# Own projections of a hybrid attention layer: value-step stores moved behind two weight loads, and the value steps ahead of the angle tables on VectorE

## Chip, cores and metric

The kernel runs on the 8 cores of one Trainium2 chip. All cores run the same program on their own share of the data; there is no exchange between them. The metric is the device time, in microseconds, of the slowest core.

## The reference

One layer: an adaptive norm of x, one wide projection, two attention branches over the same tokens (stick-breaking attention, and latent attention with rotary keys), each multiplied by a gate, one output projection and a gated residual. Sequence 2048, width 1024, 8 heads in each branch, all in float32. What matters for the change is the projection and the stick-breaking branch:

```
ada = silu(c) @ w_ada + b_ada
shift, scale, gate = split(ada, 3)
h = rms_norm(x, norm_w) * (1 + scale) + shift
q_sb, k_sb, v_sb, g_sb, c_q, c_kv, k_rope, g_mla = split(h @ w_in)
...
log_keep = where(strict, log_sigmoid(-z), 0)
after = cumsum(log_keep, reverse=True) - log_keep
w = where(strict, exp(log_sigmoid(z) + after), 0)
o_sb = (w @ v_sb) * silu(g_sb)
...
ang = positions[..., None] * inv_freq      # tables of cos and sin for the rotary keys
...
return x + gate * (concat(o_sb, o_mla) @ w_out)
```

The kernel does not multiply the weights w with the values. It multiplies the running products of what is kept with the differences of neighbouring value rows. These differences are the value steps: row n of the values subtracted from row n - 1.

## The kernel before

Each core projects keys, values and latents of all 2048 tokens itself, and owns every eighth token as a query. The program is a row of stages with a barrier between them. `project_sb` makes keys, values and latents of all tokens; `project_own` makes queries, gates and the query latent of the core's own 256 tokens; `attend_sb` is the stick-breaking attention; `latent_projections` and `attend_mla` are the other branch and the output. Each engine has its own list of instructions, written out by hand in its block of the stage (`sp` for SyncE, `pool` for GpSimd, `act`, `dve` and `pe`), and waits on semaphores. A wait stops everything behind it in that engine's list. Nearly all DMAs are issued by SyncE.

Matmuls are made in three passes of split operands: each weight tile is copied to a rounded high part, and a low part holds the rest.

**The stage of the change, project_own.** It works through 12 weight blocks (`NF = 3 * PAIRS`) of 1024 x 128, loop variable `f`: 4 for the queries, 4 and 4 for the two gates. For one block:

- SyncE loads `ow_raw` (512 KB). There are 4 buffers (`SLOTS`). The first two weights are loaded late in the stage before; the third and fourth at the start of this one (L799); the fifth to the twelfth in the loop at L821, each behind a wait for `s_f >= f - SLOTS + 1`, that is for TensorE's block that used the buffer.
- ScalarE copies it to the high part (`weights(f)`, L859); GpSimd (for the first block VectorE) subtracts to get the low part (L838, L969).
- TensorE makes 24 matmuls (L1020 to L1022). Before block f it also waits for VectorE's eviction of block f - 3.
- ScalarE and VectorE evict the result (`evict(f)`, L867 and L901 for queries, L872 and L906 for gates).

ScalarE's list is: weights 0 to 3, then for each f: evict f, weights f + 4, and after f = 1 the high part of the query latent's weight `cq_raw` (L891), after f = 2 the sines of the angle tables (L887).

Beside that the stage does some smaller things:

- *Value steps.* `value_step` (L272) subtracts two tiles in SBUF: the values of tile n in `v_out`, and the same rows shifted by one, `v_prev`, which SyncE read back from HBM (`load_previous`, L260). The result goes to HBM (`store_steps`, L266, which waits for the step). 14 of the 16 tiles are done in the stage before; the last two (n = 14, 15) fall into this one. The next stage reads all steps back as `vs` (L831).
- *Angle tables.* `angles()` on VectorE (L932 to L948) makes the arguments of the sines from two small inputs, `posi` and `freq` (L802, L803): 13 instructions on 128 x 288 elements or fewer and two on `kr`.
- *Gate sums.* `gate(k)` adds up the third part of the adaptive norm from 8 gate weights `ada_g` (512 KB each, 3 buffers), one after each block from the third on. The load of gate weight k is issued by `load_gate(k)` (L816), directly behind the load of projection weight k + 4. From the fourth on it waits for the sum that used its buffer. The second one waits for both stores of value steps to have landed, since its buffer lies over `v_out`:

```
def load_gate(k):
    if k == 1:
        for i in range(2):
            sp.wait_ge(s_dv_st[i], 16 * (NB // 2))
    reached(sp, s_acc, k + 1 - GATE_SLOTS)
    sp.dma_start(mem.ada_g[k % GATE_SLOTS][:], t["w_gate"][k])
```

When all gate sums are done, TensorE adds them over the partitions (L1029), SyncE issues the loads of `vs`, and the next stage starts.

Of the kernel before, what the change touches and what calls it, by code (L numbers as in the profile page):

```python
# [22 lines left out]
P = 128  # L23
# [3 lines left out]
NB = S // P  # L27
# [18 lines left out]
TPC = CH // P  # L46
# [5 lines left out]
SLOTS = 4  # L52
# [35 lines left out]
def reached(eng, sem, count):  # L88

    if count > 0:  # L90
        eng.wait_ge(sem, count)
# [159 lines left out]
def load_previous(sp, mem, n, v_dram, s_v_st, s_prev, s_dv):  # L251

    sp.wait_ge(s_v_st[n % 2], 16 * (n // 2 + 1))
    if n > 0:
        sp.wait_ge(s_v_st[(n - 1) % 2], 16 * ((n - 1) // 2 + 1))
    reached(sp, s_dv, n - 1)
    if n == 0:
        sp.dma_start(mem.v_prev[0][1:P, :], v_dram[0:P - 1, :]).then_inc(s_prev[0], 16)
    else:
        sp.dma_start(mem.v_prev[n % 2][:], v_dram[n * P - 1:(n + 1) * P - 1, :]).then_inc(s_prev[n % 2], 16)  # L260


def store_steps(sp, mem, n, dv_dram, s_dv, s_dv_st):

    sp.wait_ge(s_dv, n + 1)
    sp.dma_start(dv_dram[n], mem.v_out[n % 2][:]).then_inc(s_dv_st[n % 2], 16)  # L266


def value_step(nc, dve, mem, n, s_prev, s_dv):

    dve.wait_ge(s_prev[n % 2], 16 * (n // 2 + 1))
    nc.vector.tensor_tensor(mem.v_out[n % 2][:], mem.v_prev[n % 2][:], mem.v_out[n % 2][:], ALU.subtract).then_inc(s_dv, 1)  # L272
# [497 lines left out]
def project_own(nc, mem, t, v_dram, dv_dram, kr_dram, s_v_st, s_prev, s_dv, s_dv_st, s_c_st, s_kr_st, s_own_w, s_v):  # L770
# [6 lines left out]
    with ExitStack() as ctx:  # L777
# [8 lines left out]
        s_acc, s_ada, s_gate, s_pos, s_gk = m.sem("acc"), m.sem("ada"), m.sem("gate"), m.sem("pos"), m.sem("gk")  # L786
# [7 lines left out]
        @block.sync  # L794
        def _(sp):
            for i in range(2):
                sp.wait_ge(s_c_st[i], 16 * (NB // 2))
            for f in range(OWN_EARLY, SLOTS):
                sp.dma_start(mem.ow_raw[f][:], t["w_own"][f]).then_inc(s_w[f], 16)  # L799
            for n in range(NB - TPC, NB):  # L800
                load_previous(sp, mem, n, v_dram, s_v_st, s_prev, s_dv)
            sp.dma_start(mem.posi[:], t["pos"]).then_inc(s_pos, 16)  # L802
            sp.dma_start(mem.freq[:], t["inv_freq"].partition_broadcast(P)).then_inc(s_pos, 16)  # L803
            sp.dma_start(mem.gain_q[:], t["q_lora_norm"].partition_broadcast(P)).then_inc(s_gain, 16)
            sp.dma_start(mem.gk_own[:], t["k_head_norm"].partition_broadcast(P)).then_inc(s_gk, 16)
            sp.dma_start(mem.cq_raw[:], t["w_cq"]).then_inc(s_cqw, 16)

            for n in range(NB - TPC, NB):
                store_steps(sp, mem, n, dv_dram, s_dv, s_dv_st)

            def load_gate(k):
                if k == 1:
# [3 lines that stand above are left out]
                sp.dma_start(mem.ada_g[k % GATE_SLOTS][:], t["w_gate"][k]).then_inc(s_gate_w[k % GATE_SLOTS], 16)  # L816

            for f in range(SLOTS, NF):

                sp.wait_ge(s_f, f - SLOTS + 1)  # L820
                sp.dma_start(mem.ow_raw[f % SLOTS][:], t["w_own"][f]).then_inc(s_w[f % SLOTS], 16)  # L821
                load_gate(f - SLOTS)

            sp.wait_ge(s_krot, 1)
            sp.dma_start(kr_dram, mem.ka[:]).then_inc(s_kr_st, 16)
            sp.wait_ge(s_kr_st, 16)
            sp.wait_ge(s_acc, KD)

            for part in reversed(range(VALUE_PARTS)):
                tiles = slice(part * PART, (part + 1) * PART)  # L830
                sp.dma_start(mem.vs[:, tiles, :], dv_dram[tiles].rearrange("n p d -> p n d")).then_inc(s_v[part], 16)  # L831
# [62 lines left out]
        def _(dve):  # L894
            def evict(f):
                dve.wait_ge(s_one, f + 1)
                if f < PAIRS:
                    for e in range(2):
                        part = slice(e * HD, (e + 1) * HD)
                        for half in range(2):  # L900
                            ins = nc.vector.tensor_tensor(mem.q_lo[half * HD:(half + 1) * HD, 2 * f + e, :],  # L901
                                                          pf[f % 4][part, 0:OWN], mem.q_hi[part, 2 * f + e, :].bitcast(F32),
                                                          ALU.subtract)
                    ins.then_inc(s_two, 1)
                else:
                    nc.vector.tensor_tensor(mem.gate[:, f - PAIRS, :], pf[f % 4][:, 0:OWN], mem.sg[f % 2][:],  # L906
                                            ALU.mult).then_inc(s_two, 1)
# [14 lines left out]
            def then(ins):  # L922

                steps[0] += 1
                ins.then_inc(s_table, 1)
                dve.wait_ge(s_table, steps[0])

            def angles():

                dve.wait_ge(s_pos, 32)  # L930
                ang, whole, over, cang = (x[:] for x in (mem.ang, mem.whole, mem.over, mem.cang))
                then(nc.vector.tensor_copy(mem.pos[:], mem.posi[:]))  # L932
                then(nc.vector.tensor_tensor(ang, mem.pos[:].unsqueeze(2).broadcast_to([P, NT, HALF]),
                                             mem.freq[:].unsqueeze(1).broadcast_to([P, NT, HALF]), ALU.mult))
                then(nc.vector.tensor_scalar(whole, ang, 1.0 / TWO_PI, None, ALU.mult))
                then(nc.vector.tensor_scalar(whole, whole, ROUNDER, None, ALU.add))
                then(nc.vector.tensor_scalar(whole, whole, -ROUNDER, None, ALU.add))
                for part in (TP1, TP2, TP3):
                    then(nc.vector.scalar_tensor_tensor(out=ang, in0=whole, scalar=-part, in1=ang, op0=ALU.mult, op1=ALU.add))
                then(nc.vector.tensor_scalar(cang, ang, float(np.pi / 2), None, ALU.add))  # L940
                then(nc.vector.tensor_scalar(over, cang, float(np.pi), -TWO_PI, ALU.is_gt, ALU.mult))
                then(nc.vector.tensor_tensor(cang, cang, over, ALU.add))
                nc.vector.tensor_scalar(ang, ang, PI_BELOW, -PI_BELOW, ALU.min, ALU.max).then_inc(s_clip, 1)
                nc.vector.tensor_scalar(cang, cang, PI_BELOW, -PI_BELOW, ALU.min, ALU.max).then_inc(s_clip, 1)

                nc.vector.tensor_tensor(mem.kb[:], mem.kr[:], mem.kr[:], ALU.mult).then_inc(s_ssr, 1)
                dve.wait_ge(s_ssr, 1)
                nc.vector.tensor_reduce(mem.ssr[:], mem.kb[:], AX.X, ALU.add).then_inc(s_ssr, 1)  # L948
# [18 lines left out]

            dve.wait_ge(s_wh, 1)
            nc.vector.tensor_tensor(mem.ow_lo[0][:], mem.ow_raw[0][:], mem.ow_hi[0][:].bitcast(F32), ALU.subtract).then_inc(s_wl0, 1)  # L969
            angles()  # L970
            for f in range(NF):
                evict(f)
                if f == 0:
                    for n in range(NB - TPC, NB):
                        value_step(nc, dve, mem, n, s_prev, s_dv)
                if f == MASK_AT:
                    dve.wait_ge(s_ramp, 1)
                    nc.vector.tensor_copy(mem.rampf[:], mem.ramp[:]).then_inc(s_ramp, 1)
                    dve.wait_ge(s_ramp, 2)
                    nc.vector.tensor_scalar(mem.mask[:], mem.rampf[:], mem.lane[:], None, ALU.is_ge).then_inc(s_ramp, 1)  # L980
                if f == 1:
                    dve.wait_ge(s_cqh, 1)
                    nc.vector.tensor_tensor(mem.cq_lo[:], mem.cq_raw[:], mem.cq_hi[:].bitcast(F32), ALU.subtract).then_inc(s_cql, 1)
                if f == ROTATED_AT:
                    rotated()
                if f == NF - 2:

                    dve.wait_ge(s_gain, 16)
                    dve.wait_ge(s_rstd, 1)
                    for n in range(OT):  # L990
                        nc.vector.scalar_tensor_tensor(out=mem.cq[:, n, :], in0=pc[n][:, 0:QR],
                                                       scalar=mem.rstd[:, NB + n:NB + n + 1], in1=mem.gain_q[:],
                                                       op0=ALU.mult, op1=ALU.mult).then_inc(s_cq, 1)
                if 0 <= f - GATE_AT < KD:
                    gate(f - GATE_AT)
# [948 lines left out]
```

## Time and profile before

| what | value |
|---|---|
| time, median of 3 runs | 667.88 us (667.75 to 668.54) |
| the profiled execution's own time | 663.33 us |
| its span on the slowest core, core 1 | 661.6 us |
| spans of the eight cores | 650.1 to 661.6 us |
| TensorE matmuls busy | 575.6 us (87%) |
| VectorE busy | 394.4 us (60%) |
| ScalarE busy | 283.7 us (43%) |
| GpSimd busy | 156.4 us (24%) |

The span goes from the first to the last instruction of a core; the program's own time is a little longer. Times in the rows are microseconds from the start of the span. PE is TensorE, DVE is VectorE, ACT is ScalarE, POOL is GpSimd and SP is SyncE; SPq is SyncE's DMA queue. A busy share is a mean over stages that are limited by different things, so the stage of the change is read by itself: on core 1 it lies between about 291 and 366 us.

### The profile page before, as it was taken

The numbers are of one execution on the slowest core, as the hardware profiler recorded it, in microseconds if no ns is written. First come the engines' busy times: TensorE is split into PE (matmuls) and PEld (weight loads), VectorE is DVE, ScalarE is ACT, GpSimd is POOL, SyncE is SP. The second block draws the span as 40 slices with busy tenths as digits, with TensorE's granted clock in tenths as the row PEclk, the third lists the DMA queues.
The fourth block names the chain that finished last, engine by engine and source line by source line (L and its number), as shares of the span: only waits on it lengthen the run. The fifth ranks groups of instructions, "written<-read, shape, count | busy, mean of one in ns | idle before, by whom it ended". The sixth has DMA issues, their size and how long they took to land. (4 is left out here: it accounts for less than half of the span.)

```text
span 661.6 us, 10044 instructions; the slowest of 8 cores (650.1 to 661.6 us)
## 1 busy us (share of the span) xinstructions
PE 575.6 (87%) x3740; PEld 528.6 (80%) x3740; DVE 394.4 (60%) x689; ACT 283.7 (43%) x646; POOL 156.4 (24%) x195
## 2 busy tenths in 40 slices
PE   0597899999999999966488799998699998989886
PEld 0597897989999898956488598887588877988886
DVE  1787853728364453716397477775543328889993
ACT  2224632322332332312542256664545557766740
POOL 1000122313030422412364000000123564443400
PEclk9999799999999999989689699999899999999999
DMA  7998062635435262535744940030503302121111
GB/s 218 315 324 299 22 195 68 216 107 165 135 136 175 80 223 71 194 106 177 248 132 172 273 110 1 1 136 0 150 1 65 64 0 80 42 80 40 41 41 65
DMA packets 36241, 82.21 MB, mean 124 GB/s; under 512 B 4305, under 2 KB 15825, under 8 KB 33504
## 3 DMA queue, kind: packets, MB, share of 16 engines
q1 hardware_dynamic: 36160, 81.53, 39.3%
q8 instruction: 30, 0.49, 0.3%
q14 instruction: 19, 0.16, 0.1%
q10 hardware_dynamic: 32, 0.03, 0.0%
HBM read 65.56 MB, written 13.89 MB: 120 GB/s over the span
## 5 line engine op out<-in xcount | busy, mean ns | idle before, releaser
L658 PE MATMUL ps_pk<-h_hi,w_hi 128*128 128x256 f32 x224 | 64.7, 289 | 2.0 <-DVE kk L524 2.0
L659 PE MATMUL ps_pk<-h_lo,w_hi 128*128 128x256 f32 x224 | 64.0, 286 | 0.0
L660 PE MATMUL ps_pk<-h_hi,w_lo 128*128 128x256 f32 x224 | 64.0, 285 | 0.0
L524 DVE TENSOR_TENSOR kk<-ps_pk,kk 64x256 fp32r<-64x256 f32 x64 | 27.1, 423 | 61.8 <-ACT kk L451 60.8
L1130 DVE TENSOR_TENSOR_SCAN prod<-kept,prod,mask 128x512 f32<-128x512 f32 x32 | 40.5, 1279 | 18.8 <-ACT kept L1088 17.7
L1020 PE MATMUL po_pf<-h_hi,ow_hi 128*128 128x256 f32 x96 | 30.4, 317 | 23.2 <-POOL ow_lo L838 17.6
L1800 PE MATMUL am_z<-qn,km 96*128 96x256 f32 (+7 forms) x256 | 45.8, 308 | 4.1 <-DVE osb L1731 2.5
L1646 ACT ACTIVATE zs<-am_z,rk 128x224 f32<-128x224 f32 (+7 forms) x128 | 40.9, 384 | 19.5 <-PE am_z L1800 19.1
L1814 PE MATMUL am_po<-e,vm 128*128 128x256 f32 (+15 forms) x256 | 44.8, 303 | 1.9 <-ACT e L1653 1.9
L1196 PE MATMUL as_po<-wt,vs 128*128 128x32 f32 (+15 forms) x256 | 45.6, 303 | 0.0
L658 PEld LDWEIGHTS ps_pk<-h_hi,w_hi 128*128 128x128 f32 x224 | 43.6, 195 | 2.5 <-DVE kk L524 2.2
L667 PE MATMUL ps_pv<-w_hi,h_hi 128*128 128x512 f32 x112 | 44.3, 395 | 0.0
L669 PE MATMUL ps_pv<-w_lo,h_hi 128*128 128x512 f32 x112 | 43.8, 391 | 0.0
L668 PE MATMUL ps_pv<-w_hi,h_lo 128*128 128x512 f32 x112 | 43.7, 391 | 0.0
L659 PEld LDWEIGHTS ps_pk<-h_lo,w_hi 128*128 128x128 f32 x224 | 43.6, 194 | 0.2
L660 PEld LDWEIGHTS ps_pk<-h_hi,w_lo 128*128 128x128 f32 x224 | 43.5, 194 | 0.0
L1800 PEld LDWEIGHTS am_z<-qn,km 96*128 96x128 f32 x256 | 38.4, 191 | 6.2 <-DVE osb L1731 3.2
L1020 PEld LDWEIGHTS po_pf<-h_hi,ow_hi 128*128 128x128 f32 x96 | 21.0, 219 | 24.5 <-POOL ow_lo L838 18.4
L1814 PEld LDWEIGHTS am_po<-e,vm 128*128 128x128 f32 x256 | 37.7, 191 | 3.2 <-issue 1.5
L1196 PEld LDWEIGHTS as_po<-wt,vs 128*128 128x128 f32 x256 | 39.4, 198 | 1.0
L408 POOL TENSOR_TENSOR h_lo<-h,h_hi 128x2048 fp32r<-128x2048 f32 x7 | 32.3, 4621 | 32.6 <-ACT h_hi L440 32.6
L1619 POOL TENSOR_TENSOR zs<-zs,stairs 128x64 f32<-128x64 f32 x64 | 28.5, 445 | 48.6 <-ACT zs L1646 48.6
(256 smaller groups left out, 1639.4 us busy)
## 6 DMA issues: line engine op xcount, KB each, us to landing
xt<-in_x_tok SPq DMA_DIRECT2D x16, 512.0 KB, 7.3
ada_w<-in_w_mod SPq DMA_DIRECT2D x8, 1024.0 KB, 22.3
h<-in_xT SPq DMA_DIRECT2D x8, 1024.0 KB, 7.3
ow_raw<-in_w_own SPq DMA_DIRECT2D x12, 512.0 KB, 6.1
w_raw<-in_w_sb SPq DMA_DIRECT2D x8, 512.0 KB, 22.1
v_dram<-v_out SPq DMA_DIRECT2D x16, 256.0 KB, 2.6
c_dram<-c_out SPq DMA_DIRECT2D x16, 256.0 KB, 5.4
dv_dram<-v_out SPq DMA_DIRECT2D x16, 256.0 KB, 2.6
```

Of the source, the lines that this page charges most:

```text
L658: nc.tensor.matmul(out, mem.w_hi[:, k, cols], hh[:, k, :], start=(k == 0), stop=False)
L659: nc.tensor.matmul(out, mem.w_hi[:, k, cols], hl[:, k, :], start=False, stop=False)
L660: mm = nc.tensor.matmul(out, mem.w_lo[:, k, cols], hh[:, k, :], start=False, stop=(k == KD - 1))
L667: nc.tensor.matmul(out, mem.h_hi[b][:, k, cols], w_hi[:, k, part], start=(k == 0), stop=False)
L668: nc.tensor.matmul(out, mem.h_lo[b][:, k, cols], w_hi[:, k, part], start=False, stop=False)
L669: mm = nc.tensor.matmul(out, mem.h_hi[b][:, k, cols], w_lo[:, k, part], start=False, stop=(k == KD - 1))
L1020: nc.tensor.matmul(out, wh[:, k, :], xo_hi[:, k, :], start=(k == 0), stop=False)
L1130: nc.vector.tensor_tensor_scan(prod[:, a:b][:, ::-1], mem.kept[n % KEEPS][:, ::-1], mask[:, ::-1], 1.0 if newest else prod[:, b:b + 1], AL ...
L1196: mm = nc.tensor.matmul(po[h % 2][:, cols], mem.vs[:, j, h // 2 * P:(h // 2 + 1) * P], mem.wt[n % RING][:, e, cols], start=False, stop=(i ...
L1646: ins = nc.scalar.activation(mem.zs[h % 2][i][:, e, :], z[place["scores", n] % BANKS][:, e, 2 * STEP * i:], ACT.Copy, scale=mem.rk[:, 2 * ...
L1800: mm = nc.tensor.matmul(out_cols, mem.km[0:QK, h, keys], mem.qn[0:QK, h, lo:], start=True, stop=True)
L1814: mm = nc.tensor.matmul(po[h % 2][:, STEP * j:OWN], stationary, mem.e[i][:, e, STEP * e:], start=(j == 0), stop=(j == NB - 1))
```

## The change

Two lists are written in another order; no instruction is added, removed or altered.

On SyncE, the two small inputs of the angle tables are loaded ahead of the two last `v_prev` tiles instead of behind them. The stores of the two last value steps stood ahead of the whole loop over the weights f = 4 to 11. They now stand inside it, behind the load of the sixth weight (f = 5 = SLOTS + 1) and ahead of `load_gate(1)`.

On VectorE, `angles()` stood ahead of the loop over f. It now stands inside it, behind the eviction of block 0 and the two value steps.

```diff
--- before.py
+++ after.py
@@ -797,16 +797,13 @@
                 sp.wait_ge(s_c_st[i], 16 * (NB // 2))
             for f in range(OWN_EARLY, SLOTS):
                 sp.dma_start(mem.ow_raw[f][:], t["w_own"][f]).then_inc(s_w[f], 16)
+            sp.dma_start(mem.posi[:], t["pos"]).then_inc(s_pos, 16)
+            sp.dma_start(mem.freq[:], t["inv_freq"].partition_broadcast(P)).then_inc(s_pos, 16)
             for n in range(NB - TPC, NB):
                 load_previous(sp, mem, n, v_dram, s_v_st, s_prev, s_dv)
-            sp.dma_start(mem.posi[:], t["pos"]).then_inc(s_pos, 16)
-            sp.dma_start(mem.freq[:], t["inv_freq"].partition_broadcast(P)).then_inc(s_pos, 16)
             sp.dma_start(mem.gain_q[:], t["q_lora_norm"].partition_broadcast(P)).then_inc(s_gain, 16)
             sp.dma_start(mem.gk_own[:], t["k_head_norm"].partition_broadcast(P)).then_inc(s_gk, 16)
             sp.dma_start(mem.cq_raw[:], t["w_cq"]).then_inc(s_cqw, 16)
-
-            for n in range(NB - TPC, NB):
-                store_steps(sp, mem, n, dv_dram, s_dv, s_dv_st)
 
             def load_gate(k):
                 if k == 1:
@@ -819,6 +816,9 @@
 
                 sp.wait_ge(s_f, f - SLOTS + 1)
                 sp.dma_start(mem.ow_raw[f % SLOTS][:], t["w_own"][f]).then_inc(s_w[f % SLOTS], 16)
+                if f == SLOTS + 1:
+                    for n in range(NB - TPC, NB):
+                        store_steps(sp, mem, n, dv_dram, s_dv, s_dv_st)
                 load_gate(f - SLOTS)
 
             sp.wait_ge(s_krot, 1)
@@ -967,12 +967,12 @@
 
             dve.wait_ge(s_wh, 1)
             nc.vector.tensor_tensor(mem.ow_lo[0][:], mem.ow_raw[0][:], mem.ow_hi[0][:].bitcast(F32), ALU.subtract).then_inc(s_wl0, 1)
-            angles()
             for f in range(NF):
                 evict(f)
                 if f == 0:
                     for n in range(NB - TPC, NB):
                         value_step(nc, dve, mem, n, s_prev, s_dv)
+                    angles()
                 if f == MASK_AT:
                     dve.wait_ge(s_ramp, 1)
                     nc.vector.tensor_copy(mem.rampf[:], mem.ramp[:]).then_inc(s_ramp, 1)
```

VectorE's list at the start of the stage, behind the low part of the first weight (L969). q_lo is the eviction of block 0, v_out0 and v_out1 are the value steps; pos, ang and whole begin the angle tables:

```order
 L969 TENSOR_TENSOR ow_lo0_90<-ow_raw0_86,ow_hi0_94 128x1024
+L901 TENSOR_TENSOR q_lo_103<-po_pf0,q_hi_102 64x256 x4
+L272 TENSOR_TENSOR v_out0_61<-v_prev0_63,v_out0_61 128x512
+L272 TENSOR_TENSOR v_out1_62<-v_prev1_64,v_out1_62 128x512
 L932 CAST pos_230<-posi_229 128x18
 L933 TENSOR_TENSOR ang_129<-pos_230,freq_231 128x288
```

The eviction of block 0 and the two steps moved from behind the 15 instructions of the tables to ahead of them.

SyncE's list from the load of the query latent's weight on, before. ow_raw0 to ow_raw3 are here the fifth to the eighth weight, ada_g0 to ada_g2 the first three gate weights, dv_dram the stores of the steps:

```order
L806 DMA cq_raw_98<-in_w_cq 128x3072
L266 DMA dv_dram<-v_out0_61 128x512
L266 DMA dv_dram<-v_out1_62 128x512
L821 DMA ow_raw0_86<-in_w_own 128x1024
L816 DMA ada_g0_126<-in_w_gate 128x1024
L821 DMA ow_raw1_87<-in_w_own 128x1024
L816 DMA ada_g1_127<-in_w_gate 128x1024
L821 DMA ow_raw2_88<-in_w_own 128x1024
```

And the same stretch now:

```order
L806 DMA cq_raw_98<-in_w_cq 128x3072
L818 DMA ow_raw0_86<-in_w_own 128x1024
L813 DMA ada_g0_126<-in_w_gate 128x1024
L818 DMA ow_raw1_87<-in_w_own 128x1024
L266 DMA dv_dram<-v_out0_61 128x512
L266 DMA dv_dram<-v_out1_62 128x512
L813 DMA ada_g1_127<-in_w_gate 128x1024
L818 DMA ow_raw2_88<-in_w_own 128x1024
```

Two projection weights and one gate weight moved past the two stores; the second gate weight, which waits for the stores, still stands behind them, and so does everything after it.

## Rows read from the trace of the kernel before

**Rows 1.** Timeline of TensorE; start us, length us, line, operation [idle before <- releaser]

```profile
308.62 0.28 PE L1022 MATMUL po_pf<-h_hi,ow_lo 128*128 128x256 f32 x1
323.15 0.58 PE L1020 MATMUL po_pf<-h_hi,ow_hi 128*128 128x256 f32 x1 [14.25 <-POOL ow_lo L838]
...
333.02 0.39 PE L1020 MATMUL po_pf<-h_hi,ow_hi 128*128 128x256 f32 x1 [2.03 <-POOL ow_lo L838]
...
354.84 0.39 PE L1020 MATMUL po_pf<-h_hi,ow_hi 128*128 128x256 f32 x1 [0.24 <-POOL ow_lo L838]
...
363.09 1.95 PE L1029 MATMUL po_pa<-ones,acc_g 128*128 128x1 f32 x16 [0.87 <-DVE acc_g L917]
```

**Rows 2.** List of waits, 290 to 366 us; in total us, times, longest

```profile
ACT ow_hi L859 <- DMA ow_raw<-in_w_own: 36.6, 8, 17.0
...
PE po_pf L1020 <- POOL ow_lo L838: 17.6, 4, 14.3
```

**Rows 3.** Timeline of ScalarE

```profile
301.07 1.53 ACT L867 ACTIVATE q_hi<-po_pf 64x256 fp32r<-64x256 f32 x4
319.62 1.06 ACT L859 ACTIVATE ow_hi<-ow_raw 128x1024 fp32r<-128x1024 f32 x1 [17.02 <-DMA ow_raw<-in_w_own]
...
323.65 1.06 ACT L859 ACTIVATE ow_hi<-ow_raw 128x1024 fp32r<-128x1024 f32 x1 [1.40 <-DMA ow_raw<-in_w_own]
...
328.96 1.06 ACT L859 ACTIVATE ow_hi<-ow_raw 128x1024 fp32r<-128x1024 f32 x1
...
339.38 1.07 ACT L859 ACTIVATE ow_hi<-ow_raw 128x1024 fp32r<-128x1024 f32 x1 [2.91 <-DMA ow_raw<-in_w_own]
...
355.00 1.06 ACT L859 ACTIVATE ow_hi<-ow_raw 128x1024 fp32r<-128x1024 f32 x1 [1.48 <-DMA ow_raw<-in_w_own]
```

**Rows 4.** Timeline of SyncE, the DMA issues

```profile
298.52 0.45 SPq L806 DMA_DIRECT2D cq_raw<-in_w_cq  x1
313.19 0.93 SPq L266 DMA_DIRECT2D dv_dram<-v_out  x2
314.16 0.46 SPq L821 DMA_DIRECT2D ow_raw<-in_w_own  x1
...
316.51 0.33 SPq L816 DMA_DIRECT2D ada_g<-in_w_gate  x1
...
318.09 0.73 SPq L821 DMA_DIRECT2D ow_raw<-in_w_own  x1
333.55 0.33 SPq L816 DMA_DIRECT2D ada_g<-in_w_gate  x1
...
348.50 0.33 SPq L816 DMA_DIRECT2D ada_g<-in_w_gate  x1
```

**Rows 5.** Timeline of VectorE

```profile
302.66 2.07 DVE L932 CAST pos<-posi 128x18 f32<-128x18 int32 x1 [7.86 <-DMA freq<-in_inv_freq]
...
310.72 1.72 DVE L901 TENSOR_TENSOR q_lo<-po_pf,q_hi 64x256 fp32r<-64x256 f32 x4
312.46 1.29 DVE L272 TENSOR_TENSOR v_out<-v_prev,v_out 128x512 f32<-128x512 f32 x2
...
332.55 0.97 DVE L914 TENSOR_SCALAR acc_g<-ada_g,csil 128x1024 f32<-128x1024 f32 x1
```

**Rows 6.** DMA issues of short stretches (298, 314, 318 us): count, KB, us to landing

```profile
cq_raw<-in_w_cq SPq DMA_DIRECT2D x1, 1536.0 KB, 10.2
...
dv_dram<-v_out SPq DMA_DIRECT2D x1, 256.0 KB, 2.7
...
ow_raw<-in_w_own SPq DMA_DIRECT2D x1, 512.0 KB, 11.2
```

**Rows 7.** Timeline of GpSimd

```profile
299.93 4.76 POOL L838 TENSOR_TENSOR ow_lo<-ow_raw,ow_hi 128x1024 fp32r<-128x1024 f32 x2 [2.90 <-ACT ow_hi L859]
```

**Rows 8.** Windows: us, busy of PE PEld DVE ACT POOL, PEclk, DMA, GB/s

```profile
334.00:336.00 2.00, 2.00 (x12) 2.00 (x12) 1.93 (x5) 1.98 (x2) 1.15 (x1) 0.54 0.79 197
```

**Rows 9.** Cores: span and mean granted clock

```profile
core 3: 660.7 us, clock 0.959
```

## The prediction

> **What bounds the kernel now.** I read the timeline of TensorE through the own projections first, because the page's chain of waits reaches back only into the last stage and says nothing of this one. The reader is to see a hole: the fourth weight block's matmuls end at 308.6 to 308.9 and the fifth block's begin at 323.15, after 14.25 us of idle time released by GpSimd's low part of the fifth weight [rows 1]. The list of waits says the same from the other side: of 17.6 us that TensorE waits for GpSimd, 14.3 are that one wait, and ScalarE waits 36.6 us in all for weights to arrive, the longest 17.0 [rows 2]. ScalarE's timeline gives the place: it takes the fifth weight at 319.62, the moment it lands [rows 3]. SyncE's timeline gives the reason: its queue issues the query-latent weight (cq_raw) at 298.52, then nothing until 313.19, when it stores two value steps; only behind them stands the fifth weight's load, at 314.16 [rows 4]. And VectorE's timeline says why the stores come so late: the angle tables run from 302.66 to 310.7 (they begin when the last of their small inputs lands), then the first eviction, then the two value steps at 312.46, done at 313.75 [rows 5]. So at this place the kernel is bound by a queue order, not by an engine or by bandwidth. Between 298.97 and 313.19 the only thing in SyncE's way is the wait for VectorE.
>
> **The change part by part.** All times are on the profiled execution's axis; the slowest core, core 1, spans 661.6 us of its 663.33. The median of the runs shown is 667.88, so it lies 4.55 us (0.7%) above; I carry the difference in microseconds over unchanged.
>
> *Fifth weight.* Its load now stands right behind cq_raw. Its one wait is for TensorE's first block, which ended by 301.07, since ScalarE evicts it then without idling [rows 3]. So it is issued at about 301, not 314.16: 13 us earlier. It does not land 13 us earlier, because cq_raw (1.5 MB), issued at 298.52, lands 10.2 us later, at 308.7 [rows 6], and the new load is queued behind it. In the backlog after 314 the fifth weight landed at 319.62 [rows 3] and the eighth, issued at 318.09 [rows 4], 11.2 us later at 329.3 [rows 6]: six 512 KB transfers in 9.7 us, 1.62 us each. That puts the fifth weight at 308.7 + 1.6 = 310.3. If the transfers shared the queue instead, its own old latency (314.16 to 319.62, 5.5 us) would give 306.6; I take 310.3, the value from the same queue under load. The first gate weight follows at 311.9 and the sixth projection weight at 313.6.
>
> *Value steps first on VectorE.* Eviction of block 0 starts when ScalarE's part ends at 302.6, takes 1.72 us, and the two steps take 1.29: done at 305.6 [rows 3, 5]. GpSimd's two passes run until 304.69 [rows 7], and the cast at 302.66 took 2.07 us, ending with them [rows 5], so the first step may be held 0.4 us: 306.0. The previous rows that the steps read are loaded behind the two small angle inputs now. Before, all four transfers stood in the queue ahead of that 302.66; if they come 1.7 us later it costs nothing, as VectorE gets there only at 304.3.
>
> *Stores of the steps.* They are ready at 306, instead of 313.19, but they stand in the queue behind cq_raw, the fifth weight, a gate weight and the sixth weight. With nothing ahead, a store landed 2.7 us after its issue [rows 6]; behind the backlog it is 313.6 + 1.6 (two of 256 KB) = 315.2. This decides the size of the gain, since the second gate weight (its load was issued at 316.51 [rows 4]) waits for both stores to have landed, because it overwrites their buffer, and behind that wait stands the seventh weight. Bounds from the nearest rows: 308.7 (issue plus 2.7) and 317.7 (306.5 plus the 11.2 of the deepest backlog). I take 315.2, because the three loads ahead are certain to be there. The Trainium skill, "DMA: Bandwidth & Descriptors", section "Queues, rings and completion order", says that one issuing engine's transfers use the same rings, that descriptors are consumed in ring order and that a semaphore increment lands only after every earlier write of that DMA engine. That rule speaks against this order of stores: by it the time is the forecast's, and without it that of the first rival below.
>
> *Seventh weight.* A gate load and the weight behind it land together 5.8 us after the gate load's issue (333.55 to ScalarE's start at 339.38), in another instance 6.5 (348.50 to 355.00) [rows 3, 4]. So it arrives at 315.25 + 5.8 = 321.1. ScalarE would be ready sooner: it takes the sixth weight at 313.6 and needs 5.31 us from there to the seventh without idle time (323.65 to 328.96) [rows 3], so 318.9. The seventh weight is thus taken at 321.1, against 328.96: 7.9 us earlier.
>
> *From there on* every step follows the seventh weight as before. TensorE starts its block 4.06 us later (328.96 to 333.02) and then has only small waits, 0.24 at 354.84; the stage ends with the gate's sums at 363.09 [rows 1], which follow the gate loads, which follow VectorE's sums (SyncE's load at 333.55 is released by the sum at 332.55) [rows 4, 5]. Nothing in this chain waits for a time of its own, and the next stage's loads are issued behind its end.
>
> *Angle tables second.* They took 8.06 us from 302.66 to the first eviction at 310.72 [rows 5], 2.07 of it the held cast; starting at 306.0 they end by 314.1, and the second eviction by 315.8. Who waits: TensorE's sixth block, which needs that eviction and starts behind the fifth, that is at 310.3 + 3.5 (319.62 to 323.15) = 313.8 and some 5 us more, 318.9 (the two blocks last 7.84 us together, from 323.15 to 2.03 before 333.02, the first longer because it starts at the low clock). So 3 us of cover; if it were gone, the excess would delay that block alone, and 2 us more would be hidden in the wait for the seventh weight. ScalarE's sines come only after that weight, 7 us later.
>
> Sum: 663.33 - 7.9 = 655.4 for the profiled execution, 667.88 - 7.9 = **660.0** for the median.
>
> **The rivals.**
> 1. *The stores are not held.* If they land within a few us of 306, the seventh weight is there before 318.9 and ScalarE's own work sets the pace: 10.1 us gained, 657.8. For it: 2.7 us in an empty queue [rows 6]. Against it: the 11.2 us of a load in a full one.
> 2. *TensorE's clock takes part of it back.* The gaps before the fifth and the seventh block remain. After the 2.03 us gap at 333 the granted clock of 334 to 336 was 0.54 on average [rows 8], so nearly all of it at the lower of the two levels (1.2 and 2.4 GHz). The seventh block would start at 321.1 + 4.06 = 325.2 and the sixth end at 313.8 + 7.84 = 321.7, a gap of 3.5 us, so a longer stretch at 1.2 GHz is possible; each 2 us at that level loses about 0.9, and TensorE has only that 0.24 to spare. Two such stretches, or a store that lands at 317.7 (seventh weight at 324.2, 4.8 gained), give 661.8 to 663.1.
> 3. *No change that can be told.* The time is that of the slowest core, and core 3, at 660.7 [rows 9], is only 0.9 us below core 1. If one of the slow cores keeps its time, for example because its transfers collide with those of the others, 667.0. Against it: the same order of code stands on every core.
> 4. *Slower: the store's wait in the middle of the weight queue.* SyncE stops at the stores with the gate loads and all weights from the seventh on behind it. If the previous rows arrive so late that the stores land after 323.1 (328.96 less 5.8 and a little), the seventh weight is later than before, and each us costs one; with stores at 325, 669.8. It needs another 8 us beyond 315.2, and the deepest backlog of the stage leaves it at 317.7.
> That the change does not do what it says can be left out: the order of instructions shows the load ahead of the stores and the steps ahead of the tables.
>
> **How the numbers follow.** Forecast 0.52, rival 1 0.13, rival 2 0.24, rival 3 0.06, rival 4 0.05. The range goes from 657.8 less the spread of the runs shown (0.8) to 663.1 plus it: 657.0 to 663.9, which leaves out rivals 3 and 4 and a little of the tails. A measurement of this kernel tells about 0.2% (1.3 us) from no change; faster 0.89 (forecast, rivals 1 and 2), same 0.06, slower 0.05.
>
> **What would show it.** Right: TensorE's gap before the fifth block about 5 us instead of 14.25; fifth weight taken near 310, seventh near 321, with ScalarE idle before it for 2 us; steps done by 306 and SyncE's second gate load near 315; the stage's last sums near 355. Wrong in size: a seventh weight at 319 or earlier (rival 1), or one at 321 with TensorE at the low clock long after it (rival 2). Wrong altogether: SyncE's second gate load behind 323, or a stage that ends 8 us earlier on core 1 and a total that does not follow.

## The result and the profile after

The changed kernel takes **662.13 us** (median of 10 runs, 659.83 to 698.55) beside 667.82 us of the kernel before on the same chip (10 runs); the ratio is 0.9912, 95% interval 0.9894 to 0.993, which is 5.9 us less (4.7 to 7.1). The profiled execution took 660.62 us and spans 658.9, again on core 1. In many runs on these chips some cores ran at a lower mean clock (0.80 to 0.93 instead of the usual 0.95 to 0.97); the ratios leave out the runs that this made longer, so some experiments below have none and all are read by the length of the stage as well, and the last column of the table leaves such cores out.

ScalarE's timeline after, in the own projections (start, length, line, operation, idle before and releaser), answers [rows 3]:

```profile
303.46 1.53 ACT L867 ACTIVATE q_hi<-po_pf 64x256 fp32r<-64x256 f32 x4
313.71 1.06 ACT L859 ACTIVATE ow_hi<-ow_raw 128x1024 fp32r<-128x1024 f32 x1 [8.72 <-DMA ow_raw<-in_w_own]
...
316.37 1.06 ACT L859 ACTIVATE ow_hi<-ow_raw 128x1024 fp32r<-128x1024 f32 x1
...
324.92 1.06 ACT L859 ACTIVATE ow_hi<-ow_raw 128x1024 fp32r<-128x1024 f32 x1 [3.27 <-DMA ow_raw<-in_w_own]
```

The three weights taken here are the fifth, sixth and seventh. The wait for the fifth went from 17.02 to 8.72 us, and the seventh comes at 324.92 instead of 328.96. In this execution the stage starts later on core 1 (its first weight load at 295.03 instead of 293.41; nothing ahead of it was changed), so within the stage the seventh weight moved from 35.55 to 29.89 us.

SyncE's timeline after answers [rows 4]; the last row is the first load of the next stage:

```profile
295.03 0.81 SPq L799 DMA_DIRECT2D ow_raw<-in_w_own  x2
...
299.19 1.11 SPq L806 DMA_DIRECT2D cq_raw<-in_w_cq  x1
301.69 0.33 SPq L818 DMA_DIRECT2D ow_raw<-in_w_own  x1
...
304.56 0.33 SPq L818 DMA_DIRECT2D ow_raw<-in_w_own  x1
307.63 0.95 SPq L266 DMA_DIRECT2D dv_dram<-v_out  x2
317.55 0.33 SPq L813 DMA_DIRECT2D ada_g<-in_w_gate  x1
317.92 0.43 SPq L818 DMA_DIRECT2D ow_raw<-in_w_own  x1
...
358.64 1.38 SPq L831 DMA_DIRECT2D vs<-dv_dram  x2
```

The hole of 14 us behind `cq_raw` is gone, and a new one of 9 us stands behind the stores, from 308.6 to 317.55: SyncE waits there for the stores to land before it may load the second gate weight, and the seventh projection weight stands behind it. Three DMA issues of the same list (count, KB, us to landing; compare [rows 6]) show why:

```profile
cq_raw<-in_w_cq SPq DMA_DIRECT2D x1, 1536.0 KB, 13.1
...
dv_dram<-v_out SPq DMA_DIRECT2D x1, 256.0 KB, 9.2
...
ow_raw<-in_w_own SPq DMA_DIRECT2D x1, 512.0 KB, 7.0
```

A store of 256 KB that landed after 2.7 us before now takes 9.2. VectorE's timeline shows that the steps themselves are early and that the tables are covered (compare [rows 5]):

```profile
305.02 1.73 DVE L901 TENSOR_TENSOR q_lo<-po_pf,q_hi 64x256 fp32r<-64x256 f32 x4 [8.61 <-ACT q_hi L867]
306.79 1.42 DVE L272 TENSOR_TENSOR v_out<-v_prev,v_out 128x512 f32<-128x512 f32 x2
308.13 0.17 DVE L932 CAST pos<-posi 128x18 f32<-128x18 int32 x1
...
316.38 1.73 DVE L901 TENSOR_TENSOR q_lo<-po_pf,q_hi 64x256 fp32r<-64x256 f32 x4 [2.02 <-ACT q_hi L867]
```

The second eviction waits for ScalarE, not for the tables. TensorE's timeline (the starts of the fifth block, the seventh and a late one) and the list of waits of 290 to 362 us answer [rows 1, 2]:

```profile
317.25 0.58 PE L1020 MATMUL po_pf<-h_hi,ow_hi 128*128 128x256 f32 x1 [6.49 <-POOL ow_lo L838]
...
328.45 0.58 PE L1020 MATMUL po_pf<-h_hi,ow_hi 128*128 128x256 f32 x1 [3.27 <-POOL ow_lo L838]
...
350.35 0.39 PE L1020 MATMUL po_pf<-h_hi,ow_hi 128*128 128x256 f32 x1 [0.32 <-POOL ow_lo L838]
```

```profile
ACT ow_hi L859 <- DMA ow_raw<-in_w_own: 31.1, 7, 8.7
...
PE po_pf L1020 <- POOL ow_lo L838: 11.4, 5, 6.5
```

TensorE's gap ahead of the fifth block fell from 14.25 to 6.49 us, and the one ahead of the seventh block rose from 2.03 to 3.27.

One core of one execution is a weak witness here, so the same points were read from the timelines of all eight cores. The table gives their means in us from the stage's first weight load (L799) on the same core; "end" is the next stage's first load. In the last column a number in brackets says how many cores it is the mean of where it is not eight. Two profiled executions stand for each of four kernels; the experiments come below.

| kernel | fifth taken | stores issued | stores landed | seventh landed | seventh taken | end | end less seventh taken | end, cores at the usual clock |
|---|---|---|---|---|---|---|---|---|
| before | 24.7 | 19.0 | 22.0 | 31.0 | 33.3 | 66.9 | 33.6 | 66.9 |
| before, again | 24.8 | 18.8 | 22.2 | 31.7 | 33.5 | 67.3 | 33.7 | 67.7 (4) |
| **after** | 17.9 | 11.2 | 22.0 | 27.8 | 27.8 | 61.5 | 33.7 | 61.5 |
| after, again | 18.3 | 11.1 | 22.1 | 28.4 | 28.4 | 62.3 | 33.9 | none |
| SyncE's order alone | 18.2 | 19.5 | 23.7 | 28.7 | 28.7 | 62.4 | 33.7 | 62.7 (6) |
| VectorE's order alone | 19.3 | 11.7 | 17.6 | 26.4 | 27.8 | 61.1 | 33.3 | 61.2 (6) |
| VectorE's order alone, again | 19.6 | 11.4 | 17.6 | 26.4 | 27.8 | 61.4 | 33.7 | 61.4 |
| seventh weight ahead of the second gate | 18.2 | 11.4 | 22.5 | 24.0 | 26.6 | 60.3 | 33.7 | 59.9 (6) |
| stores on ScalarE's queue | 19.1 | 11.4 | 21.0 | 26.5 | 27.5 | 61.3 | 33.8 | 61.3 |
| latent weight behind the fifth | 12.7 | 11.6 | 21.3 | 27.1 | 27.1 | 61.0 | 33.8 | 60.2 (6) |
| weights first | 12.2 | 11.5 | 20.6 | 22.2 | 23.7 | 58.2 | 34.5 | 57.7 (6) |
| weights first, again | 12.9 | 11.3 | 21.3 | 22.9 | 24.1 | 57.8 | 33.7 | 57.8 |

Means of the same kernel differ by up to 0.8 us between two executions, so a difference in this table counts from about 1 us on. The stage became 5.4 and 5.0 us shorter (66.9 against 61.5, and 67.3 against 62.3), on every one of the eight cores (by 3.4 to 10.4 us in the first pair), which is about the 5.9 us. And one column hardly moves in any kernel: from the seventh weight to the stage's end it is 33.3 to 33.9 us on the mean, with one exception (34.5; 33.9 without the two cores of that execution at the lower clock). On single cores at the usual clock it lies between 31.8 and 36.8 us, and what sets it was not tried.

### The profile page after: what moved, and what is told of

Its sections match the earlier page's. It is cut to its first block and busy times, and to the rows that moved or that the text cites. A ratio compares the mean times of both kernels' runs of the same rounds, so it can differ in the third digit from the quotient of the medians.

```text
span 658.9 us, 10044 instructions; the slowest of 8 cores (645.8 to 658.9 us)
## 1 busy us (share of the span) xinstructions
PE 577.3 (88%) x3740; PEld 529.6 (80%) x3740; DVE 391.0 (59%) x689; ACT 283.4 (43%) x646; POOL 156.7 (24%) x195
## 5 line engine op out<-in xcount | busy, mean ns | idle before, releaser
L524 DVE TENSOR_TENSOR kk<-ps_pk,kk 64x256 fp32r<-64x256 f32 x64 | 27.1, 423 | 61.8 <-ACT kk L451 60.8
L1130 DVE TENSOR_TENSOR_SCAN prod<-kept,prod,mask 128x512 f32<-128x512 f32 x32 | 40.5, 1279 | 19.5 <-ACT kept L1088 18.5
L1646 ACT ACTIVATE zs<-am_z,rk 128x224 f32<-128x224 f32 (+7 forms) x128 | 40.9, 383 | 19.6 <-PE am_z L1800 19.2
L1020 PE MATMUL po_pf<-h_hi,ow_hi 128*128 128x256 f32 x96 | 30.5, 318 | 17.0 <-POOL ow_lo L838 11.4
L1088 ACT ACTIVATE kept<-as_z 128x512 f32<-128x512 f32 x48 | 27.9, 597 | 26.5 <-PE as_z L1162 25.3
```

The lines of the kernel that those rows point to most:

```text
L1130: nc.vector.tensor_tensor_scan(prod[:, a:b][:, ::-1], mem.kept[n % KEEPS][:, ::-1], mask[:, ::-1], 1.0 if newest else prod[:, b:b + 1], AL ...
L1646: ins = nc.scalar.activation(mem.zs[h % 2][i][:, e, :], z[place["scores", n] % BANKS][:, e, 2 * STEP * i:], ACT.Copy, scale=mem.rk[:, 2 * ...
```

## The experiments

The theory was that of the prediction: the stage ends a fixed time after the seventh weight, the seventh weight comes when the second gate weight's load may be issued, and that is when the stores have landed in a queue that the loads ahead of them fill. Its rivals: TensorE's gap ahead of the fifth block is what was lost; the weights' supply as such is the bound, so that no order helps; the stores would land at once if they had a queue to themselves. The letters in the expectations are shorthand for these and stand there with their numbers.

### SyncE's order alone

After's SyncE list, with the tables back ahead of the steps on VectorE:

```diff
+            angles()
             for f in range(NF):
                 evict(f)
                 if f == 0:
                     for n in range(NB - TPC, NB):
                         value_step(nc, dve, mem, n, s_prev, s_dv)
-                    angles()
```

> SyncE's new order alone; VectorE makes the angle tables first, as before. All times from the stage's first weight load. Theory Q (the stores' landing is set by the queue, so VectorE's order matters little): the steps are done at about 20 us instead of 13, the stores go out into a queue that is nearly empty by then and land at 22 to 23 us, as they do in the change (20.1 to 23.4); seventh weight taken at 25 to 30 us; time 660.5 to 663.5, ratio to before 0.989 to 0.994. Rival V (the gain comes from VectorE's order): stores land at 24 us or later and time is 664.5 to 668, ratio 0.995 to 1.0.

Measured: 662.68 us (12 runs) against 668.8, ratio 0.9927 (0.9882 to 0.9971); stage 62.4. SyncE's timeline of core 1, one of the three cores where the stores were latest:

```profile
291.89 0.81 SPq L799 DMA_DIRECT2D ow_raw<-in_w_own  x2
...
301.23 0.33 SPq L818 DMA_DIRECT2D ow_raw<-in_w_own  x1
314.12 3.13 SPq L266 DMA_DIRECT2D dv_dram<-v_out  x2
319.02 0.33 SPq L813 DMA_DIRECT2D ada_g<-in_w_gate  x1
```

The steps are 8 us later than in after (stores issued at 19.5 instead of 11.2 on the mean), but the stores land at 23.7 instead of 22.0, since the queue ahead of them has been emptied meanwhile. Here core 1 issues them 22.2 us into the stage and SyncE goes on at 27.1, 4.9 us later, where after took 9.9. So of the 8 us that VectorE's order gains, 1.7 reach the landing and about 1 the stage's end. The landing lies between the theory's forecast (22 to 23) and its rival's (24 or later), and behind 24 on those three cores; the time and the ratio are the theory's.

### VectorE's order alone

Before's SyncE list, with the tables behind the steps:

```diff
-            angles()
             for f in range(NF):
                 evict(f)
                 if f == 0:
                     for n in range(NB - TPC, NB):
                         value_step(nc, dve, mem, n, s_prev, s_dv)
+                    angles()
```

> VectorE's new order alone; SyncE's list is that of before, with the stores ahead of the fifth weight. Theory Q: steps done and stores issued at 10 to 13 us instead of 18 to 22, landed at 18 to 20 us behind the query latent's weight (16 to 18), the fifth weight issued at once behind them and landed at 19 to 21; the second gate load is issued at 18 to 20 us, earlier than in the change (20 to 23.5), and the seventh weight is taken at 25 to 28; time 658.5 to 662, ratio 0.986 to 0.992: as fast as the whole change or a little faster. Rival S (the weights must be ahead of the stores): the fifth weight lands 3 us or more behind that of the change, and time is 664 to 668, ratio above 0.994.

> The kernel of the second experiment (VectorE's new order alone) once more, for its time. Theory P: seventh weight taken at 26.5 to 29 us, stage ends at 60 to 62.5 (mean of 8 cores), as in the change, ratio to before 0.987 to 0.994. Rival S (the new order of SyncE is needed): ratio 0.995 or more.

Measured: the first time 672.36 us with no ratio (7 runs); the second 661.6 us (8 runs) against 667.62, ratio 0.9916 (0.9886 to 0.9947): as much as the whole change. The stage is 61.1 and 61.4. SyncE and ScalarE on core 5 of the second, its slowest:

```profile
293.09 0.81 SPq L799 DMA_DIRECT2D ow_raw<-in_w_own  x2
...
305.35 0.93 SPq L266 DMA_DIRECT2D dv_dram<-v_out  x2
306.32 0.46 SPq L821 DMA_DIRECT2D ow_raw<-in_w_own  x1
...
310.26 0.33 SPq L816 DMA_DIRECT2D ada_g<-in_w_gate  x1
```

```profile
311.77 1.06 ACT L859 ACTIVATE ow_hi<-ow_raw 128x1024 fp32r<-128x1024 f32 x1 [9.11 <-DMA ow_raw<-in_w_own]
...
314.76 1.06 ACT L859 ACTIVATE ow_hi<-ow_raw 128x1024 fp32r<-128x1024 f32 x1 [0.36 <-DMA ow_raw<-in_w_own]
...
320.08 1.06 ACT L859 ACTIVATE ow_hi<-ow_raw 128x1024 fp32r<-128x1024 f32 x1
```

The stores stand behind `cq_raw` alone, land 6.2 us after their issue on the mean (SyncE goes on after 4.9 here), and the second gate weight follows at 17.2 us, not at 22.5. The seventh weight is there early, but ScalarE takes it no sooner (no idle time ahead of 320.08): its chain from the fifth weight sets the pace now, and the fifth weight is some 1.4 us later than in after. Stage and ratio are as the theory forecast. Either half of the change alone thus gives nearly all of it. Both clear the same wait out of the same queue, and it can be cleared once.

### The seventh weight ahead of the second gate weight

After, with the second, third and fourth gate weights loaded only behind the eighth projection weight, so that no wait for the stores stands ahead of the seventh:

```diff
-                load_gate(f - SLOTS)
+                if f == 2 * SLOTS - 1:
+                    for k in range(1, SLOTS):
+                        load_gate(k)
+                elif f not in (SLOTS + 1, SLOTS + 2):
+                    load_gate(f - SLOTS)
```

> The change, and the loads of the seventh and eighth weight moved ahead of the second gate load, so that they no longer stand behind the wait for the stores. Theory Q: the seventh weight lands at 23 to 26 us and ScalarE takes it without idle time, about 5.3 us behind the sixth, at 24 to 27.5 instead of 25 to 30; time 657 to 660.5, ratio 0.984 to 0.989. Rival C (what follows is set by TensorE at the low clock or by VectorE's gate sums): time as the change, 661 to 663, ratio 0.990 to 0.993.

Measured: 667.83 us (6 runs) against 668.8, ratio 0.9899 (0.9816 to 0.9982); stage 60.3. The stores land as late as in after (22.5), yet the seventh weight lands at 24.0 instead of 27.8 to 28.4: it was the wait for the stores that held it. Only 1.2 to 2 us of the 4 show in the stage, because ScalarE takes the weight at 26.6, when its own chain from the fifth weight gets there. The landing and the taking are the theory's; the ratio lies at the edge of the rival's span, and its interval holds both.

### The stores on ScalarE's queue

After, with the two stores issued by ScalarE behind its first eviction instead of by SyncE:

```diff
-                if f == SLOTS + 1:
-                    for n in range(NB - TPC, NB):
-                        store_steps(sp, mem, n, dv_dram, s_dv, s_dv_st)
...
                 evict(f)
+                if f == 0:
+                    for n in range(NB - TPC, NB):
+                        act.wait_ge(s_dv, n + 1)
+                        nc.scalar.dma_start(dv_dram[n], mem.v_out[n % 2][:]).then_inc(s_dv_st[n % 2], 16)
```

> The change, with the two stores issued by ScalarE behind its first eviction, so that they don't stand in SyncE's queue. Theory Q: they land 3 to 5 us after their issue (at 14 to 17 us), the second gate load is issued there or as soon as SyncE comes to it, and the seventh weight is there before 26 us and taken about 5.3 us behind the sixth; time 657 to 661, ratio 0.984 to 0.990. Rival E (the DMA engines themselves are the queue): the stores still land at 20 us or later, and time is that of the change, ratio 0.990 to 0.993.

Measured: 671.39 us (6 runs), no ratio; the profiled execution took 658.89 us, and the stage is 61.3. Core 1, the issue and the two stores' way to landing:

```profile
303.66 1.41 ACTq L878 DMA_DIRECT2D dv_dram<-v_out  x2
```

```profile
dv_dram<-v_out ACTq DMA_DIRECT2D x1, 256.0 KB, 10.0
...
dv_dram<-v_out ACTq DMA_DIRECT2D x1, 256.0 KB, 11.3
```

And the DMA queues of 308 to 310.5 us there (packets, MB, share of 16 engines), q10 being ScalarE's and q1 SyncE's:

```profile
q1 hardware_dynamic: 156, 0.62, 68.1%
q10 hardware_dynamic: 148, 0.28, 28.6%
```

With a queue to themselves the stores still land 10.0 and 11.3 us after their issue on core 1 (the first of them 6.7 to 8.2 us after it on the other cores), and on the mean both have landed at 21.0 us instead of 22.0. So the theory's forecast of 14 to 17 us failed, and its rival's of 20 or later came. In the stretches before, q10 moved nothing until 307, and then the two queues shared the DMA engines, in these 2.5 us 148 packets of one to 156 of the other. What holds the stores is, but for 1 us, not their place in SyncE's list but the DMA engines, which the loads issued ahead keep busy until about 313. The Trainium skill, "DMA: Bandwidth & Descriptors", section "Issuing engines are not separate DMA queues", says that transfers of different issuing engines run on the same 16 DMA engines and interleave; the two rows agree.

### The query latent's weight behind the fifth weight

After, with `cq_raw` loaded behind the fifth weight instead of ahead of it:

```diff
-            sp.dma_start(mem.cq_raw[:], t["w_cq"]).then_inc(s_cqw, 16)
...
                 sp.dma_start(mem.ow_raw[f % SLOTS][:], t["w_own"][f]).then_inc(s_w[f % SLOTS], 16)
+                if f == SLOTS:
+                    sp.dma_start(mem.cq_raw[:], t["w_cq"]).then_inc(s_cqw, 16)
```

> The change, with the query latent's weight (1.5 MB) loaded behind the fifth weight instead of ahead of it. Times from the stage's first weight load; the stage ends where SyncE loads the steps back (means over 8 cores: before 66.9, change 61.5). Theory P (the stage's end is the seventh weight's taking plus 33.6 us, whatever comes before it): the fifth weight lands at 12.5 to 14.5 us instead of 15.7 to 19.3 and TensorE's gap before its block shrinks to 2 us or less, but the second gate load and the seventh weight stay where they are (27 to 30), so the stage ends at 60.5 to 63 and the time is that of the change (ratio to before 0.988 to 0.995). Rival G (TensorE's gap is the loss): the 4 us of the smaller gap show in the stage's end, 57 to 59, and the ratio is 0.981 to 0.987.

Measured: 669.58 us (7 runs) against 675.67, ratio 0.9846 (0.9765 to 0.9926, too wide to tell from after); stage 61.0. TensorE's timeline on core 1, the starts of the fifth, sixth and seventh block:

```profile
305.54 0.39 PE L1021 MATMUL po_pf<-h_hi,ow_hi 128*128 128x256 f32 x1 [0.39 <-POOL ow_lo L839]
...
312.62 0.38 PE L1021 MATMUL po_pf<-h_hi,ow_hi 128*128 128x256 f32 x1 [3.95 <-POOL ow_lo L839]
...
319.16 0.39 PE L1021 MATMUL po_pf<-h_hi,ow_hi 128*128 128x256 f32 x1 [1.91 <-POOL ow_lo L839]
```

The fifth weight is taken 5.2 us earlier than in after (12.7 instead of 17.9) and TensorE's gap ahead of its block is all but gone (0.39), but the seventh weight comes only 0.7 to 1.3 us earlier and the stage is 0.5 to 1.3 us shorter. On the mean of the eight cores that gap was 12.6 us in before, 6.5 in after and 1.1 here. So what after had left of the gap was not worth its length: closed alone, it opens again behind the next blocks. The stage is in the span that the theory forecast; the ratio is in the rival's, but its interval covers both.

### All weights first

After, with `cq_raw` and the stores behind the sixth weight, and the first four gate weights behind the eighth. It joins the ideas of the two edits above that move weights:

```diff
-            sp.dma_start(mem.cq_raw[:], t["w_cq"]).then_inc(s_cqw, 16)
...
                 if f == SLOTS + 1:
+                    sp.dma_start(mem.cq_raw[:], t["w_cq"]).then_inc(s_cqw, 16)
                     for n in range(NB - TPC, NB):
                         store_steps(sp, mem, n, dv_dram, s_dv, s_dv_st)
-                load_gate(f - SLOTS)
+                if f == 2 * SLOTS - 1:
+                    for k in range(SLOTS):
+                        load_gate(k)
+                elif f >= 2 * SLOTS:
+                    load_gate(f - SLOTS)
```

> The change, with SyncE's list written as fifth weight, sixth weight, query latent's weight, stores, seventh weight, eighth weight, then the first three gate loads; VectorE as in the change. Theory P: fifth weight at 12.5 to 14.5, sixth at 14 to 17, query latent's weight at 18.5 to 21 (its high part stands in ScalarE's list between the sixth and the seventh weight), seventh landed at 21.5 to 24 and taken at 24 to 26 instead of 25 to 30; stage ends at 57.5 to 60, 2 to 4 us before the change, ratio to before 0.981 to 0.988. Rival D (the gate loads, now last, hold VectorE's sums and with them the weights from the ninth on): stage ends at 61 or later, ratio 0.989 or more.

> The kernel of the sixth experiment (fifth and sixth weight, query latent's weight, stores, seventh and eighth weight, then gate loads) once more, for its time. Theory P: stage ends at 57 to 59.5 us (mean of 8 cores), 3 to 4 before the change, so the ratio to before is 0.982 to 0.988. Rival D (what is won in the stage is lost in the stages behind it): the stage ends as early, and the ratio is 0.989 or more.

Measured: the first time 666.5 us with no ratio (7 runs, lowest 654.68); the second **657.52** us (6 runs) against 667.62, ratio 0.9852 (0.9821 to 0.9884). The stage is 58.2 and 57.8 us long, on the mean 9.1 shorter than before's two and 3.9 shorter than after's. ScalarE's timeline on core 4 of the second, whose stage starts at 292.83:

```profile
306.42 1.06 ACT L863 ACTIVATE ow_hi<-ow_raw 128x1024 fp32r<-128x1024 f32 x1 [3.88 <-DMA ow_raw<-in_w_own]
...
309.07 1.06 ACT L863 ACTIVATE ow_hi<-ow_raw 128x1024 fp32r<-128x1024 f32 x1
...
312.03 2.77 ACT L895 ACTIVATE cq_hi<-cq_raw 128x3072 fp32r<-128x3072 f32 x1 [1.90 <-DMA cq_raw<-in_w_cq]
...
316.39 1.06 ACT L863 ACTIVATE ow_hi<-ow_raw 128x1024 fp32r<-128x1024 f32 x1
```

The seventh weight is taken at 23.7 and 24.1 us on the mean, and ScalarE no longer waits for it, but for 0.8 us on one core of the second execution. The late gate weights cost little on the mean: the distance to the end is 33.9 in the first execution (six cores at the usual clock) and 33.7 in the second, though 36.8 on that one's slowest core, core 4. Stage and ratio are as the theory forecast. Of the versions tried this has the shortest stage, and its ratio's interval lies just clear of the change's (0.9884 against 0.9894).

### Both kernels again

The kernels before and after unchanged, as a measure of what an execution varies by.

> The kernel before once more, for the spread of the stage between profiles: seventh weight taken at 31 to 37 us, stage ends at 64 to 70 on each core, mean 66 to 68; ratio 1.0 within its interval. If the mean differs by over 1.5 us from 66.9, differences of that size between the experiments say nothing.

> The change once more, for the same reason: seventh weight taken at 25 to 30 us, second gate load issued at 20 to 23.5, stage ends at 59 to 64 on each core, mean 60.5 to 62.5; ratio 0.987 to 0.995.

Measured: before 673.24 us (12 runs), ratio to itself 0.9982 (0.9912 to 1.0051); after 671.52 us (12 runs, lowest 660.0), no ratio. Their stages, 67.3 and 62.3, are the second rows of the table. In the first execution of before core 1 took the seventh weight at 35.55, near the upper end of the eight cores' 30.8 to 36.5; in the second it took it at 31.8, and core 5 at 36.4. Which core is late is not fixed.

## Why the prediction was right in its direction and off in its size

The forecast was 660.0 us, 7.9 less than before, with a range from 657.0 to 663.9; measured are 662.13, and 5.9 less (4.7 to 7.1). Within the stage, on core 1, in us from its first weight load (293.41 in the prediction's axis):

| step | predicted | after, core 1 | after, mean of eight |
|---|---|---|---|
| fifth weight taken | 16.9 | 18.7 | 17.9 |
| steps done | 12.6 | 13.2 | |
| second gate weight issued (stores landed) | 21.8 | 22.5 | 22.0 |
| seventh weight taken | 27.7 | 29.9 | 27.8 |

- **A queue order was the bound: right.** No instruction was removed, and the stage is 5.0 to 5.4 us shorter. But the prediction showed it by TensorE's gap of 14.25 us, which is no measure of the price. From before to after its mean fell by 6.1 us, about as the stage did, yet with the latent weight second it fell by another 5.4 and moved the end by hardly more than the spread; and with VectorE's order alone it is 7.7 and 8.0 us, longer than in after, in a stage that is no longer.
- **The fifth weight at 310.3: late by 1.8 us on core 1.** Its transfer did stand behind `cq_raw`, which took 13.1 us instead of the 10.2 of [rows 6]; the fifth weight's load is now issued 2.5 us behind it, where nothing was before, but that this is the reason is not shown. In this kernel no later step waited for the fifth weight itself, as ScalarE idles ahead of the seventh.
- **The steps done at 306.0: 0.6 late**, and the stores landed when the three loads ahead let them: 21.8 predicted, 22.5 and 22.0 measured. On core 1 everything landed in the order of the list: `cq_raw` at 17.3, the fifth weight at 18.7, the gate weight at 19.9, the sixth weight at 21.1, the stores at 21.8 and 22.5. The choice of 315.2 between 308.7 and 317.7 held, with some luck: `cq_raw` landed 2.0 us later than the 15.3 of the sum (1.3 on the mean), and the four transfers behind it took 5.2 us instead of 6.5 (5.4 on the mean). Rival 1, stores that land at once, fell: not even in another queue did they, and where they stand behind `cq_raw` alone they need some 6 us, not 2.7.
- **From the seventh weight on everything follows: right.** End less seventh taken is 33.6 before and 33.7 after. Rival 2's clock took nothing that shows there: behind the seventh weight, and behind a gap of TensorE of 3.27 us where 3.5 were predicted, the clock was low for two windows, as it was before (one is [rows 8]). The first two windows are after's, the third is the other one of before (us, busy time of PE, PEld, DVE, ACT and POOL, granted clock, DMA share, GB/s):

```profile
328.00:330.00 2.00, 1.55 (x7) 1.55 (x8) 0.33 (x1) 1.92 (x6) 0.40 (x1) 0.62 0.94 274
330.00:332.00 2.00, 2.00 (x12) 2.00 (x12) 1.93 (x5) 1.98 (x2) 1.20 (x1) 0.53 0.66 258
...
336.00:338.00 2.00, 2.00 (x11) 2.00 (x11) 2.00 (x1) 0.46 (x2) 1.23 (x1) 0.60 0.84 291
```

The time measured does lie in rival 2's span (661.8 to 663.1), but by neither of its ways: the clock lost no more than before, and the stores landed at 22.5 us into the stage, not at the 24.3 that its 317.7 means.

- **The angle tables are covered: right.** They end at 314.4, and the second eviction begins 2.0 us later, behind ScalarE.
- **Rivals 3 and 4 did not come**: every core's stage became shorter, and no core's stores landed later than 23.4 us into it in the profiled execution.
- **The step that was off is the sum's term of 7.9 us, the seventh weight at 321.1 against 328.96.** It measured 5.7 on core 1 (35.55 to 29.89) and 5.5 on the mean of the cores (33.3 to 27.8). The first of the two numbers was good: 27.7 into the stage against a mean of 27.8, and the 5.8 us from the second gate load's issue to the seventh weight is the mean of after's eight cores too. But those eight lie between 4.7 and 8.1, and core 1 had 7.4. The second number, 328.96, was core 1's own in one execution, 2.2 us above the mean of the eight. So a time that turned out to be the average one was subtracted from the value of a core that was late; core 1 was 2.1 above the mean again in after. With the means, and worked out only now, 667.88 - 5.5 = 662.4, beside 662.13 measured; this takes the part behind the stage as unchanged, which is the open point.

What stays open: core 1 left the stage 4.47 us earlier (363.11 to 358.64) and the whole execution was 2.7 us shorter. On the mean of the cores at the usual clock the part behind the stage took 297.2 us (eight cores) and 297.8 (four) in the two executions of before, and 299.1 in after. In the eight other executions that have such cores, whose code behind the stage is the same, it took 298.2 to 300.3. That all nine lie above both of before speaks for a give-back of 1 to 2 us behind a stage that ends earlier, but two executions of before are few, and what would give it back was not tried.

## What to carry to other kernels

Ahead of pricing a gap, look for the first point behind which the distance to the stage's end stays the same whatever happens ahead of it (here the seventh weight, on the mean of the cores), and price the change by when that point moves; the length of the widest idle time of the busiest engine was not the price. In these runs a store in the middle of an in-order list of loads landed when the loads ahead had, and another issuing queue gained it 1 us, so what waits for its landing belongs behind everything that does not. Two edits that clear the same wait don't add up, and a time that holds for the average core is to be subtracted from an average over the cores, not from the slowest core of one execution.

## What the runs showed of the hardware beyond that

- The end of a landing is a thin tail. In after, SyncE's queue kept the DMA engines 84.5 to 97.7% busy from 307.6 to 315, then 27.2% in 315 to 317, while the stores still had not landed (the second gate load was issued at 317.55). With the stores on ScalarE's queue it was 15 to 21% of q1 and under 5% of q10 from 313 to 316. So some 2 to 3 us of the later store's 9 to 11 pass at a low DMA share; why the last packets are late no run here shows.
- The attention stage's length, from its first instruction to its last on one core, falls into two groups in the first profiled executions of before and after, 90.9 to 92.6 us and 94.2 to 96.6, and which cores are in the longer one differs between executions (cores 1, 3 and 5 in before, 1, 3, 5 and 6 in after, 1, 2, 4 and 7 with the stores on ScalarE's queue). That helps to decide which core is slowest, and so how much of a shorter stage a single execution shows.
